# An RWKV inverse whose results land on the opposite partition half, with its order of work set by fractional labels

**Profile.** The page is one execution under the profiler, slowest core; times in us unless marked ns, Lnnn a source line. Parts: engine busy times, 40 slices in busy tenths (PEclk is TensorE's granted clock), DMA queues, the critical chain, the costliest instruction groups (busy, mean ns, idle before and its releaser), DMA issues. The chain is left out here.

```text
span 2885.3 us, 50959 instructions
## 1 busy us (share of the span) xinstructions
PE 2581.8 (89%) x21484; PEld 2075.4 (72%) x21484; DVE 1138.5 (39%) x2121; ACT 869.6 (30%) x1580; POOL 350.3 (12%) x339
## 2 busy tenths in 40 slices
PE   5798889997998887888899999678999999889999
PEld 2356569996667776776599985445999966548999
DVE  1233543334314555543333333452333322625443
ACT  1133433333113333231233232331333322533332
POOL 0000020110013334331111100001111100002111
PEclk7799989998999999999899999758999999998999
DMA  8722046664220000000366642002666522113331
GB/s 274 230 88 73 28 155 197 204 199 118 73 88 21 11 7 7 7 7 5 117 204 198 194 157 82 19 0 88 199 193 193 176 98 82 50 59 116 118 130 66
DMA packets 310241, 312.66 MB, mean 108 GB/s; under 512 B 14306, under 2 KB 308012, under 8 KB 309932
## 3 DMA queue, kind: packets, MB, share of 16 engines
q1 hardware_dynamic: 302784, 304.08, 32.9%
q10 hardware_dynamic: 7276, 5.95, 0.7%
HBM read 305.55 MB, written 4.46 MB: 107 GB/s over the span
## 5 line engine op out<-in xcount | busy, mean ns | idle before, releaser
L586 PE MATMUL psum<-parts 128*128 128x384 f32 x6144 | 1117.8, 340 | 42.3 <-POOL parts L668 42.3
L586 PEld LDWEIGHTS psum<-parts 128*128 128x128 f32 x6144 | 1074.5, 190 | 89.4 <-issue 45.0
L682 DVE TENSOR_TENSOR parts<-slab,parts 128x2048 fp32r<-128x2048 f32 x128 | 293.5, 2293 | 207.1 <-ACT parts L628 207.1
L628 ACT ACTIVATE parts<-slab 128x2048 fp32r<-128x2048 f32 x128 | 244.2, 1908 | 374.1 <-PE psum L586 368.8
L382 DVE SCALAR_TENSOR_TENSOR xT<-psum,mod,xT 128x128 f32<-128x128 f32 x320 | 118.2, 413 | 445.4 <-PE psum L586 281.0
L803 PE MATMUL psum<-hT,slab 128*128 128x384 f32 x672 | 231.0, 499 | 13.6 <-DVE hT L364 13.5
L674 POOL TENSOR_TENSOR parts<-room_mlp,parts 128x384 fp32r<-128x384 f32 x128 | 130.2, 1018 | 878.4 <-DVE room_mlp L692 878.4
L803 PEld LDWEIGHTS psum<-hT,slab 128*128 128x128 f32 x672 | 130.7, 195 | 100.4 <-issue 18.3
L668 POOL TENSOR_TENSOR parts<-hT,parts 128x384 fp32r<-128x384 f32 x32 | 31.9, 1003 | 1126.9 <-ACT parts L659 1126.9
L692 DVE TENSOR_TENSOR room_mlp<-hT 128x384 f32<-128x384 f32 x128 | 71.4, 558 | 246.6 <-ACT hT L633 246.6
L633 ACT ACTIVATE hT<-psum 128x384 f32<-128x384 f32 x128 | 62.9, 491 | 328.0 <-PE psum L586 328.0
(11 more groups left out here) (237 smaller groups left out, 3118.8 us busy)
## 6 DMA issues: line engine op xcount, KB each, us to landing
slab<-in_mlp_w SPq DMA_DIRECT2D x128, 1024.0 KB, 5.3
ada_slab<-in_ada_w SPq DMA_DIRECT2D x96, 1024.0 KB, 7.5
slab<-in_da_wqkv SPq DMA_DIRECT2D x24, 1024.0 KB, 5.1
slab<-in_rwkv_wrkv SPq DMA_DIRECT2D x12, 1024.0 KB, 5.2
slab<-in_da_wo SPq DMA_DIRECT2D x8, 1024.0 KB, 5.1
slab<-in_swa_wqkv SPq DMA_DIRECT2D x6, 1024.0 KB, 5.0
slab<-in_rwkv_wo SPq DMA_DIRECT2D x4, 1024.0 KB, 5.1
slab<-in_swa_wo SPq DMA_DIRECT2D x4, 1024.0 KB, 5.3
```

The lines of the kernel that those rows point to most:

```text
L586: mm = nc.tensor.matmul(out, x(a), y(b), start=first and n == 0, stop=last and n == 2)
L628: nc.scalar.activation(w[:, r % 2, 0], slab[:, g % SLOTS], ACT.Copy).then_inc(sem("hi_ready"), 1)
L682: nc.vector.tensor_tensor(w[:, r % 2, 1], slab[:, (start + r) % SLOTS], w[:, r % 2, 0].bitcast(F32), ALU.subtract).then_inc(split_ready, 1)
```

**Starting point.**

| | us |
|---|---|
| median of 3 runs (2887.18 to 2888.81) | 2887.68 |
| the profiled execution, its own time | 2887.49 |
| its span, first to last instruction | 2885.3 |
| RWKV steps j = 0 to 7, from 873.9 to 1353.1 | 479.2 |
| a full step (j = 1 to 6) | 61.9 to 64.7 |
| the last step (j = 7, no next tile) | 41.2 |

**Computes.**

```python
def step(s, inp):
    rt, wt, kt, vt, at, bt = inp
    sa = jnp.einsum('bhvk,bhk->bhv', s, at)
    s = s * wt[:, :, None, :] + sa[..., None] * bt[:, :, None, :] + vt[..., None] * kt[:, :, None, :]
    return s, jnp.einsum('bhvk,bhk->bhv', s, rt)
...
s_f, y_f = wkv_scan(s0[:, 0], r_h, heads(decay[0]), kd[0], v_h, -kk, b_vec[0], False)
s_b, y_b = wkv_scan(s0[:, 1], r_h, heads(decay[1]), kd[1], v_h, -kk, b_vec[1], True)
y = y_f + y_b
```

**Modification.**

**Layout.** X is written to the partition half opposite to its inputs, and TTr is kept on the half opposite to T. Now TTr·X reads one half and writes the other (an off-diagonal quadrant), while X·TTr reads and writes the same half (a diagonal quadrant), and the two are issued in turn for each i: all four quadrants. X and TTr·X of a direction go to bank G+2z, X·TTr to bank G+2z+1; the two row halves of the array now write one bank, in its two partition halves. `taw` reads TTr and A from the new half; A is turned there directly (`other_half`).

**The first TTr** is no longer made by POOL. PE turns T (12 matmuls, `tt_turned`) and ACT copies it (`tt_ready`). `cv` goes to one bank, and its copy to SBUF is a plain one. The products run over chunks outside and heads inside. DVE makes `t_new` before `inv_ready`.

**Order.** Slots and sections are gone. Both parts yield labels on one scale, and `weave` puts a side section ahead of a main section whose label is not smaller. A level takes 4.2 on that scale, its second half starts 1.8 later and direction 1 another 0.9.

```diff
-            SECTIONS, SLOTS_ALL = 22, 30
+            LEVEL, END = 4.2, 100.0
+            def level_at(lev, z, second):
+                return LEVEL * (lev - 1) + (1.8 if second else 0.0) + 0.9 * z
+            APPLY_AT, TRANSFER_AT, LOCAL_AT, WALK_AT, OUT_AT = (22.0, 23.2), (25.0, 26.2), (28.5, 29.5), (32.0, 34.0, 36.0), 38.0
...
-                section = next(side, SECTIONS + 1)
-                for slot in main:
-                    while section <= allowed(slot - 1):
-                        section = next(side, SECTIONS + 1)
+                label = next(side, END)
+                for at in main:
+                    while label <= at:
+                        label = next(side, END)
...
                     for z in range(2):
-                        yield 11 + 6 * z
+                        yield 22.0 + 8 * z
...
+                        else:
+                            n.wait("a_ready", 1)
+                            n.wait("tt_ready", 1)
...
+                        for i in range(6):
+                            for q_ in range(2):
+                                q = head_half(q_)
+                                mm = nc.tensor.matmul(psum[head_half(1 - q_), G + 1, i * CH:(i + 1) * CH], T[q, z, i],
+                                                      K["ident64"][q], start=True, stop=True)
+                        n.inc("tt_turned", mm)
...
-                        st.inc("x_done", blocks64(G + 2 * z, 0, LM[:, z], T[:, z]))
+                        for i in range(6):
+                            for q_ in range(2):
+                                q = head_half(q_)
+                                mm = nc.tensor.matmul(psum[head_half(1 - q_), G + 2 * z, i * CH:(i + 1) * CH], LM[q, z, i],
+                                                      T[q, z, i], start=True, stop=True)
+                        st.inc("x_done", mm)
...
-                        if lev < LEVELS - 1:
-                            blocks64(G + 2 * z, 0, TTr[:, z], X[:, z])
-                        st.inc("inv_done", blocks64(G + 2 * z, 3 * CH, X[:, z], TTr[:, z]))
+                        for i in range(6):
+                            if lev < LEVELS - 1:
+                                for r_ in range(2):
+                                    r = head_half(r_)
+                                    nc.tensor.matmul(psum[head_half(1 - r_), G + 2 * z, i * CH:(i + 1) * CH], TTr[r, z, i],
+                                                     X[r, z, i], start=True, stop=True)
+                            for r_ in range(2):
+                                r = head_half(r_)
+                                mm = nc.tensor.matmul(psum[r, G + 2 * z + 1, i * CH:(i + 1) * CH], X[r, z, i], TTr[r, z, i],
+                                                      start=True, stop=True)
+                        st.inc("inv_done", mm)
...
-                        n.link("pstep", nc.gpsimd.tensor_tensor(TTr[:, z], LA[:, z], over(pairs[:, z], 6), ALU.mult))
-                        n.inc("tt_ready", nc.gpsimd.tensor_tensor(TTr[:, z], TTr[:, z], over(K["ident64"], 6), ALU.add))
...
+                        n.inc("tt_ready", nc.scalar.activation(TTr[:, z].rearrange("p i t -> p (i t)"), bank(G + 1, TOK),
+                                                               ACT.Copy))
...
-                        st.inc("inv_ready", nc.vector.tensor_tensor(six(TTr[:, z]), blocks_at(z, 3 * CH), six(TTr[:, z]),
-                                                                    ALU.add))
                         if lev < LEVELS - 1:
-                            st.inc("t_new", nc.vector.tensor_tensor(six(T[:, z]), blocks_at(z, 0), six(T[:, z]), ALU.add))
+                            st.inc("t_new", nc.vector.tensor_tensor(T[:, z], bank(G + 2 * z, 6, CH), T[:, z], ALU.add))
+                        st.inc("inv_ready", nc.vector.tensor_tensor(TTr[:, z], bank(G + 2 * z + 1, 6, CH), TTr[:, z], ALU.add))
```

**Estimate beforehand.** PE bounds the kernel, by its matmuls and its waits for DVE, ACT or POOL. Six full steps -31 us, step 0 -4.7, the last -7.5, first preparation +1.5: total -42, forecast 2846 us, range 2818 to 2870.

**Effect.** The edit saved 1.8% of the run time.

| | before | after |
|---|---|---|
| median, us | 2887.43 (4 runs) | 2835.02 (4 runs, 2830.99 to 2841.61) |
| ratio, 95% interval | | 0.9823 [0.9802, 0.9844] |
| profiled span, us | 2885.3 | 2832.9 |
| end of RWKV step 7 | 1353.1 | 1302.6 |
| step 0, end | 933.2 | 933.2 |

The kernel is 52 us faster; the forecast was 42, with a range of 2818 to 2870. A second set of five runs of the changed kernel gave 2833.87. All but 2 us of the gain lies ahead of 1302.6, in steps 1 to 7.

The account below looks back on a forecast made before the run.

Parts of the forecast that it names:

- The mechanism: Second steps of levels 1 to 4: four quadrants instead of two, 16.3 ns a record instead of 28.3.
- The rival of the shared bank: X, tt_turned, cv and last level's product: row halves cannot write one bank together, 57 ns a record, 2968 us; chance 0.05.
- The idle time: PE's waits in a full step: 10.0 us against 10.9 before, so -0.9; bounds 5 and 14.
- taw z = 0: PE waits about 1.5 us there for the last inv_ready, which stands behind kt, rate and bt on DVE.
- a_turned: PE waits for the next tile's first T on DVE: about 2.2 us for z = 0, 1.6 for z = 1.
- the rest: Waits at low and tok of z = 1, the walk and the output: about 1.8 us together.
- The inverse: Second steps of levels 1 to 4, 8 blocks of 48 records on four quadrants: -4.6 us a step.
- tt_turned: PE turns the first T, 2 x 24 more records on two quadrants: +1.4 us a step.
- The clock term: At the products: one long hole slows the clock, several short ones do not; -1.1 us a step.
- Step 0: No tile to finish: -4.6 + 1.4 and about 1.5 of gaps, -4.7 us; the preparation ahead of it +1.5.
- The last step: Levels without side work fall from 4.84 us to 3.3, and 1.5 of a 2.12 us wait goes: -7.5 us.
- rival 1: Full steps: new waits at taw, a_turned and low reach 13 us instead of 10; 2868 us; chance 0.14.

Follow-up runs that it names:

- the undone order: The changed kernel with its new layout and first TTr on PE, but woven by the sections and slots of the kernel before; 2872.25 us, ratio 0.9944.
- split kernel: The changed kernel with off-diagonal pairs issued before all diagonal ones in the second steps of levels 1 to 4; 2848.64 us, ratio 0.9862.
- the last: The changed kernel with first T earlier, bonus late, small weights early, bb ahead of the scans and kd ahead of LM; 2774.94 us, ratio 0.9612.

**Why the prediction was right, and where it was off.**

**The mechanism held.** Second steps of levels 1 to 4 go on four quadrants at about 15 ns a record (16.3 forecast); X stays at two. The rival of the shared bank fell at once: the Trainium skill, "TensorEngine Tiling (Array Packing)", "Restrictions and Gotchas", says that row tiles cannot access one bank simultaneously; here X takes 0.87 us for 24 records with both row halves in one bank, no more than a block of 24 took with a bank for each, and four quadrants into two shared banks reach about 15 ns.

**The idle time** came out as forecast, 10.0 us in step 2, in part by luck. X of level 5 1.6 forecast and 2.0 measured; the products 0.5 and 0.6; taw z = 0 1.5 and 0.8; taw z = 1 0.8 and 0; a_turned 2.2 and 1.6 forecast, 2.27 and 1.79 measured; the rest 1.8 and 2.5. Queue order read from the program, with durations from the trace, found the waits and came within 0.2 us for a_turned and the products; the 1.5 us too many at taw were made up by the 1.1 too few at X and in the rest.

**The inverse was undersized.** PE spent 22.1 us in the inverse of step 2 before and 16.1 after (counted as for the undone order): -6.0 where I had -4.6. I costed only the interleaved blocks, and at a pace a little too slow. The split kernel still stands at 19.1, so half of the -6.0 comes without the interleaving, from neighbouring blocks that now use different quadrants and, some 0.5 us of it, from inverse blocks behind the products that had run at half clock before. Taw takes 0.4 us less, cv 0.4, low 0.3 and the local part 0.2, which I had at 0; I put that down to overlap at borders, but no run takes it alone. tt_turned cost +1.5, the products gained 0.9 (forecast +1.4, -1.1). Together PE's work fell by 6.7 us in step 2, forecast 4.3.

**The clock term was wrong in its reason.** I wrote that several short holes do not slow the clock. The waits ahead of X of level 5 and of a_turned are no longer than 2.3 us, yet behind the last one PE ran at half clock in step 3 and not in step 2. Step 3 by window, and a_turned on its PE timeline:

```profile
1088.10:1092.10 4.00, 1.71 (x24) 1.41 (x26) 2.33 (x7) 0.87 (x2) 0.11 (x1) 0.88 0.00 0
1092.10:1096.10 4.00, 4.00 (x68) 3.62 (x66) 0.00 (x0) 0.98 (x2) 0.00 (x0) 0.50 0.01 2
```

```profile
1091.87 1.54 PE L1630 MATMUL psum<-const,room 128*64 128x128 f32 x12 [1.78 <-DVE room L1995]
```

The same block took 0.88 us behind a hole of 1.79 in step 2, at 1038.02 above. In steps 4 and 5 half clock came also behind the 2.3 us ahead of X of level 5, and lay around the products after all, against the sign that no window there would fall below 0.9 (step 4):

```profile
1124.40:1128.40 4.00, 3.56 (x82) 3.59 (x86) 3.96 (x4) 0.49 (x1) 3.96 (x4) 0.61 0.02 4
```

So the half clock moved to the new holes rather than went. Of the twelve full steps in the two profiles of the changed kernel three have a clock of 1.00 throughout (54.2 to 54.3 us); the other nine take 0.7 to 2.4 us more. What decides whether a hole of this length is followed by half clock isn't settled.

**Step 0** gained nothing (forecast -4.7, and +1.5 ahead of it). The +1.5 did not come: the first block of the inverse starts 120.8 us behind the first projection in both profiles of the changed kernel, and 121.8 before (PE timelines of the block, before and after).

```profile
876.42 1.72 PE L1643 MATMUL psum<-room 64*64 64x64 f32 x48
```

```profile
874.29 1.61 PE L1667 MATMUL psum<-room 64*64 64x64 f32 x48
```

The loss lies in step 0 itself. In the profiled execution PE waited 1.84 us for a small weight, then ran at half clock (PE timeline, then a window):

```profile
881.79 0.92 PE L1524 MATMUL psum<-room 64*128 64x384 f32 x4 [1.84 <-DMA room<-in_rwkv_g]
```

```profile
885.00:890.00 5.00, 5.00 (x59) 3.33 (x62) 0.91 (x2) 2.04 (x5) 1.99 (x2) 0.50 0.00 0
```

The forecast had no term for that load: the lora matmuls of tile 1 stand earlier in PE's order now, and the load did not move with them. It is not all of it: in the second profile of the changed kernel PE waited 1.46 us there, step 0 ran at 0.91 and ended 2.7 us earlier, near the -3.2 that the two terms make together.

**The last step** gained 6.2 (forecast 7.5). A level without side work takes 1286.75 - 1283.52 = 3.23 us, as forecast (3.1 to 3.4; 4.84 before):

```profile
1283.52 1.78 PE L1667 MATMUL psum<-room 64*64 64x64 f32 x46 [0.96 <-DVE room L2010]
...
1286.75 1.72 PE L1667 MATMUL psum<-room 64*64 64x64 f32 x43
```

**The sum** then: six steps -44 instead of -31 (7.4 each, 5.2 forecast), step 0 with its preparation 0 instead of -3.2, the last -6.2 instead of -7.5, and 2 us behind the steps. In step 2 itself, on which the sum was made, it is -7.6: idle as forecast, and 2.4 us more off PE's work, the undersized inverse and the borders. Two errors of opposite sign, the inverse and step 0, left the total 11 us from the forecast; that they partly cancel is luck. Two sums of the prediction are slightly off, and neither decides anything: half of -30 to +24 around 2846 is 2831 to 2858, not 2828 to 2861, and rival 1's step gains 2.2 - 1 = 1.2 us, not 1.5.

**The split between the two parts** was the weak point, though the total doesn't show it. In a full step the prediction adds -4.6 for the quadrants, +1.4 for the turn of T and -2.0 for the order; added up over all steps as the prediction does, that is some -27 for the layout with the turn of T and -15 for the order. The runs give nearly the reverse: the layout in the old order -15, the new order -37 on top of it. What failed in the working is that the quadrants' gain was added as if nothing but PE's own work stood in its way; in the old order the waits took most of it. Whether the order needs the layout as much is not shown: the old layout in the new order was not run. The new order without interleaving still gives 39, so most of the gain does not hang on the interleaving.

**What to carry to other kernels.**

A faster engine gains only up to the next wait on its path: look for the operation that it waits for, and for what stands ahead of that one in its own queue. Here moving the first T ahead of mt, qe and a walk link on DVE, with PE's order unchanged, was worth 48 us, nearly as much as the whole change. Undo the parts of such a change one at a time before crediting either: the sum of terms can come out near while their split is wrong.

**What the hardware showed.**

- Two matmuls overlap when their quadrants differ, across the border of two blocks too: in the split kernel records of two different lines start in turn for some six records each, at 15 ns a record, though the program has one run behind the other.
- A DVE operation on two SBUF inputs takes 0.55 us alone; beside POOL's tensor_tensor operations 1.15 to 1.36 were seen. The Trainium skill, "SBUF — State Buffer", "Who interferes with whom", says that only the port pair shared by DVE and GpSimd causes contention, as an exclusive lock. The rows of bt agree that there is contention (1.15 beside POOL's r in the changed kernel, 0.56 behind it in the last); that it is a lock they don't show. Either side can pay: rate kept 0.55 us where POOL's bonus operation took 1.81 instead of 1.24. Moving POOL's work in time, without removing any, was worth 0.7 us a full step.
- Not expected: a hole of 1.78 us was followed by half clock in step 3, one of 1.79 by full clock in step 2, with the same instructions around it.
